# A four-layer hybrid decoder trunk on eight cores: the second half's q, k, v beside the first attention, p's weights outside the weight ring, the longer attentions begun behind norm 1, and every other relu squared on ScalarE

## The chip, the cores and the metric

The kernel runs on the 8 cores of one Trainium2 chip, one sequence of the batch on each core; the cores don't exchange data. The time is the device time of the slowest core in microseconds. The matrix engine is TensorE (PE in the profile, its weight loads PEld), VectorE is DVE, ScalarE is ACT, GpSimd is POOL (here it issues the weight transfers), SyncE is SP (it issues those of the activations).

## The reference

Each of four layers works on h of 2048 positions by 1024 channels:

```python
hn = rms_norm(h, norm1_g[i])
proj = hn @ w_in[i]                                   # 1024 -> 2816
a_b, a_c, a_h, q, k, v, c_u, c_v = jnp.split(proj, split_idx, axis=-1)
y_a = a_b * short_conv(a_c * a_h, conv_w[i])
q = rms_norm(q.reshape(bsz, s_len, ATTN_HEADS, HEAD_DIM), q_norm_g[i])
k = rms_norm(k.reshape(bsz, s_len, ATTN_HEADS, HEAD_DIM), k_norm_g[i])
y_b = stick_breaking_attention(q, k, v)               # 8 heads x 64, strictly causal
y_c = spatial_gating(gelu(c_u), gelu(c_v), sgu_norm_g[i], sgu_w[i], sgu_b[i])
h = h + jnp.concatenate([y_a, y_b, y_c], axis=-1) @ w_out[i]
f = jnp.square(jax.nn.relu(rms_norm(h, norm2_g[i]) @ w_ff1[i]))   # 1024 -> 4096
h = h + f @ w_ff2[i]
gate = jax.nn.sigmoid(rms_norm(h, norm3_g[i]) @ w_ple_gate[i])
h = h + gate * (p[i] @ w_ple_proj[i])
```

The attention's weights are exp(log_beta + suffix), where suffix sums log_sigmoid(-z) over the later keys.

## The kernel before

Channels lie on partitions, positions in the free dimension. A sequence is worked in two halves (`hf` 0 and 1) of 1024 positions, each in two blocks `j` of 512. H holds one half of h in float32; the other waits in memory (`hd`). XN holds the normed half in bf16, QY, K and V hold both halves, F holds 16 of the 32 chunks of the hidden layer.

Each engine has a program of its own, written out by hand in the same order of work; semaphores tie them. The stages of a layer and half are: `inproj` (q and k in 16 groups of 8 matmuls with one statistics matmul each, then the SGU and convolution parts, then v), `attention`, `tail` (output projection `out`, norm 1, `ff1` and `ff2` in two halves `fh`, squares for norm 2) and `gate` (gate, projection of p, norms). In the tail a chunk of `ff1` is one group of 8 matmuls; ScalarE takes its relu from PSUM into FT, VectorE squares FT into F, and `ff2` reads F.

An attention works through pairs of heads, query blocks of 512 and key windows of 256, in steps: 24 for the first half and 56 for the second, of which each query block's first is only half as wide (8 in either). A step has two rounds of scores in the same two PSUM banks (0 and 1), so the second round waits for the exponential of the first (L947); VectorE forms two terms of the pair (L1175, L1181), ScalarE takes a logarithm (L957), TensorE sums it in banks 2 and 3, ScalarE takes the exponential of the sums (L964), VectorE multiplies (L1188), TensorE adds the values up in bank 4.

From the second attention on, the tail of the half before runs beside the attention: the tail's TensorE program is a generator that yields behind each matmul, and `attention` takes a share of a total (`MM_BESIDE`, 1040 of about 1176) at three places of each step (7, 4 and 9 twentieths). The tail's groups then use only banks 5, 6 and 7. ScalarE and VectorE follow: at each of these places they do the tail's groups that TensorE has reached by then (`reached`). The first attention (layer 0, half 0) has nothing beside it, and `inproj(0, 1)` follows it.

Weights go through a ring of six slots (`wlist`, `NSLOT`), loaded by POOL in the order of use; a slot is loaded when the last matmul that uses its present content is done. p's weights (`proj`) are the last entry of each gate stage and so take the slot of one of the last `ff2` weights; they are used right behind the first gate group (L594). Lines that the change and the prediction touch: `qk_groups`, the inner `qk_stat` and `qk_end` (the statistics of a q/k group and their inverse root), L1088 (scaling q or k), L1024 (scaling xn), L848 (relu), L1050 (its square), L824 (squares for the norms), L426 (weight loads).

## Time and profile before

| | us |
|---|---|
| timed, three runs: median (lowest, highest) | 4136.48 (4133.03, 4610.45) |
| profiled execution | 4153.99 |
| its span, slowest core (4) | 4152.4 |
| its spans on the eight cores | 4128.7 to 4152.4 |
| TensorE busy (share of the span) | 3833.1 (92%) |
| VectorE busy | 2730.5 (66%) |
| ScalarE busy | 2166.9 (52%) |
| p's weights, L594's waits for them, eight | 42.1 |

Most executions of this kernel agree within 0.3%; the highest of the three timed ones is a disturbed one. TensorE's busy time is modelled at its ends, so a stretch can show it busy without it being at its peak. The other engines' shares are averages over stages with different limits.

### The profile page before, as it was taken

To read this page: it belongs to the slowest core of one execution; us is meant where nothing else is said; L and a number is where in the kernel's file an instruction comes from. 1 tells how busy PE (TensorE), PEld (TensorE's weight loads), DVE (VectorE), ACT (ScalarE), POOL (GpSimd) and SP (SyncE) were. 2 spreads that over 40 slices of the span, in tenths; PEclk is the share of its full clock that TensorE was granted. 3 is DMA by queue.
4 is the path that set the end of the run, shared out by engine and by line. 5 is a ranking of instruction groups with operands and counts; after the bars stand their busy time and mean duration, and the time that the engine had idled before them with its cause. 6 is when DMAs were issued, how large, how long until landed. Compare 5 with 4: busy or idle time off the path is not lost.

```text
span 4152.4 us, 57989 instructions; the slowest of 8 cores (4128.7 to 4152.4 us)
## 1 busy us (share of the span) xinstructions
PE 3833.1 (92%) x19072; PEld 1677.7 (40%) x19072; DVE 2730.5 (66%) x3472; ACT 2166.9 (52%) x2988; POOL 369.3 (9%) x429
## 2 busy tenths in 40 slices
PE   7569999999998999989999989999999898999899
PEld 3224333354444433335444533334444353334344
DVE  4655888656555788855665588866656568885434
ACT  4464667455436566744544466746444547673312
POOL 1000000010111000001010100010111010001110
PEclk9668999999999999999999999999999999999999
DMA  8215335494558433376455833357545753435754
GB/s 153 23 43 55 41 42 58 49 156 54 63 67 148 52 41 42 51 121 97 54 65 77 140 40 44 42 66 142 64 57 65 136 70 38 51 41 98 116 73 91
DMA packets 468879, 303.54 MB, mean 73 GB/s; under 512 B 7920, under 2 KB 426992, under 8 KB 468592
## 3 DMA queue, kind: packets, MB, share of 16 engines
q0 software_dynamic: 428816, 222.62, 44.7%
q1 hardware_dynamic: 39776, 77.21, 6.4%
q8 instruction: 166, 2.72, 0.3%
q14 instruction: 121, 0.99, 0.1%
HBM read 488.84 MB, written 33.55 MB: 126 GB/s over the span
## 4 chain that ended last, share of the span: by engine, by line
PE 70%; DVE 12%; ACT 10%; issue 5%; DMA 2%; ACTq 0%; DVEq 0%; SPq 0%; POOLq 0%
PE PS L519 32%; PE PS L574 16%; ACT e L947 7%; PE PS L714 4%; DVE e L1175 4%; DVE u L1181 3%; PE PS L678 3%; DVE xn L1024 3%; PE PS L553 2%; PE PS L752 2%; PE PS L530 2%; PE PS L729 2%; PE PS L718 2%; PE PS L739 2%; PE PS L594 1%
## 5 line engine op out<-in xcount | busy, mean ns | idle before, releaser
L519 PE MATMUL PS<-xn,W 128*128 128x512 bf16 x7168 | 1711.0, 386 | 27.8 <-DVE qy L1088 16.9
L519 PEld LDWEIGHTS PS<-xn,W 128*128 128x128 bf16 x7168 | 695.3, 99 | 876.0 <-issue 157.9
L574 PE MATMUL PS<-f,W 128*128 128x512 bf16 x4096 | 945.0, 380 | 3.4 <-DVE qy L1195 1.9
L947 ACT ACTIVATE e<-PS 128x1024 f32<-128x1024 f32 (+1 forms) x640 | 596.6, 932 | 373.9 <-PE PS L718 247.3
L1188 DVE TENSOR_TENSOR e<-e,dm 128x1024 bf16<-128x1024 f32 (+1 forms) x640 | 685.6, 1113 | 61.4 <-ACT dm L964 61.3
L1175 DVE SCALAR_TENSOR_TENSOR e<-e 128x1024 f32<-128x1024 f32 (+1 forms) x320 | 357.9, 1118 | 353.1 <-ACT e L947 352.8
L574 PEld LDWEIGHTS PS<-f,W 128*128 128x128 bf16 x4096 | 387.5, 98 | 473.7 <-issue 45.3
L1030 DVE TENSOR_TENSOR h<-h,PS 128x512 f32<-128x512 f32 x384 | 257.4, 683 | 299.3 <-PE PS L574 242.5
L1050 DVE TENSOR_TENSOR f<-FT 128x512 bf16<-128x512 f32 x512 | 342.1, 688 | 148.4 <-ACT FT L848 148.4
L426 POOL DMA_DIRECT2D W<-w_ff x256 | 223.8, 876 | 2425.7 <-PE PS L519 1187.8
L848 ACT ACTIVATE FT<-PS 128x512 f32<-128x512 f32 x512 | 304.4, 594 | 244.0 <-PE PS L519 234.3
L957 ACT ACTIVATE l<-u 128x1024 bf16<-128x1024 f32 (+1 forms) x320 | 310.1, 969 | 224.1 <-DVE u L1181 223.5
L964 ACT ACTIVATE dm<-PS 128x1024 bf16<-128x1024 f32 (+1 forms) x320 | 300.1, 938 | 241.5 <-PE PS L729 238.7
L714 PE MATMUL PS<-qy,k 64*128 64x512 bf16 (+1 forms) x1280 | 246.2, 378 | 162.8 <-ACT e L947 155.7
L1181 DVE TENSOR_TENSOR u<-e 128x1024 f32<-128x1024 f32 (+1 forms) x320 | 358.0, 1119 | 34.4 <-DVE e L1175 1.4
L1024 DVE SCALAR_TENSOR_TENSOR xn<-h,vec,r 128x512 bf16<-128x512 f32 x384 | 260.0, 747 | 67.5 <-ACT r L836 67.3
L824 ACT ACTIVATE xn<-h 128x512 bf16<-128x512 f32 x256 | 159.0, 624 | 275.2 <-DVE h L1030 275.2
L714 PEld LDWEIGHTS PS<-qy,k 64*128 64x128 bf16 x1280 | 68.5, 94 | 429.4 <-issue 429.4
L752 PE MATMUL PS<-e,v 128*64 128x512 bf16 (+1 forms) x1280 | 194.2, 384 | 6.5 <-DVE e L1188 6.4
L729 PE MATMUL PS<-l,cB 128*128 128x512 bf16 (+1 forms) x640 | 188.1, 378 | 1.1 <-ACT l L957 1.1
L426 POOL DMA_DIRECT2D W<-w_in x88 | 77.2, 880 | 816.1 <-PE PS L609 467.1
L1065 DVE TENSOR_TENSOR FT<-FT,PS 128x512 f32<-128x512 f32 x128 | 87.4, 683 | 90.7 <-PE PS L594 65.6
(75 smaller groups left out, 2636.6 us busy)
## 6 DMA issues: line engine op xcount, KB each, us to landing
W<-w_ff POOLq DMA_DIRECT2D x256, 512.0 KB, 7.2
W<-w_in POOLq DMA_DIRECT2D x88, 512.0 KB, 11.3
hd<-h SPq DMA_DIRECT2D x12, 2048.0 KB, 13.2
h<-hd SPq DMA_DIRECT2D x12, 2048.0 KB, 19.9
h<-x SPq DMA_DIRECT2D x8, 2048.0 KB, 17.8
W<-w_out POOLq DMA_DIRECT2D x32, 512.0 KB, 9.3
W<-w_ple_gate POOLq DMA_DIRECT2D x32, 512.0 KB, 10.3
out<-h SPq DMA_DIRECT2D x16, 512.0 KB, 2.9
```

The costliest lines, as they stand in the source:

```text
L426: e.dma_start(out=wview(i), in_=src).then_inc(sems[slot], up(slot, *key, n=16))
L519: ins = e.matmul(bk, wv[:, i, oc * 128:(oc + 1) * 128], XN[:, i, js(j)], start=i == 0, stop=i == 7)
L574: ins = e.matmul(bk, wv[:, i % 8, (o % 2) * 128:(o % 2 + 1) * 128], F[:, i, js(j)], start=i == 0, stop=i == 15)
L714: ins = e.matmul(PS[:, hh, c0:512], K[rows, hp, wi * 256 + r:wi * 256 + r + 255:2], QY[rows, hp, tt * 512 + c0:(tt + 1) * 512], start=True ...
L848: e.activation(out=t1, in_=banks_of["ff1", l, hf, fh, j, fc], func=AF.Relu).then_inc(sems["relu"], up("relu", l, hf, fh, j, fc))
L947: e.activation(out=e_of(t, r)[:, :, c0:512], in_=PS[:, 0:2, c0:512], func=AF.Exp).then_inc(sems["ez"], up("ez", l, hf, t, r))
L957: e.activation(out=L2[:, t % 2, :, c0:512], in_=U[:, :, c0:512], func=AF.Ln, bias=1.0).then_inc(sems["lp"], up("lp", l, hf, t))
L1024: ins = e.scalar_tensor_tensor(out=XN[:, c, js(j)], in0=H[:, c, js(j)], scalar=vcol(l, (V_G1, V_G2, V_G3)[n] + c), in1=R[:], op0=ALU.mult, ...
L1050: e.tensor_tensor(out=F[:, fc, js(j)], in0=t1, in1=t1, op=ALU.mult).then_inc(sems["fb"], up("fb", l, hf, fh, j, fc))
L1175: e.scalar_tensor_tensor(out=eb, in0=ea, scalar=1.0, in1=eb, op0=ALU.add, op1=ALU.mult).then_inc(sems["eg"], up("eg", l, hf, t))
L1181: e.tensor_tensor(out=U[:, :, c0:512], in0=ea, in1=eb, op=ALU.add).then_inc(sems["eu"], up("eu", l, hf, t))
L1188: e.tensor_tensor(out=a_of(t, r)[:, :, c0:512], in0=e_of(t, r)[:, :, c0:512], in1=Dm[:, :, c0:512], op=ALU.mult).then_inc(sems["am"], up(" ...
```

## The change

Five things are done, and one comes with them.

1. The first attention (layer 0, half 0) gets work beside it: norm 1 of the second half, its 16 q/k groups with their statistics, and v (344 yields, `MM_FIRST`, spread over its 24 steps). `inproj` is split into `in_qk`, `in_rest` and `in_v` for this; behind the attention only `in_rest(0, 1)` is left. Beside the attention a q/k group takes bank 5 or 6, and the statistics and the norms take bank 7. The weights of this stage are loaded in the new order.
2. p's weights leave the ring. They are loaded into YC's half, ahead of the first gate weight, on a semaphore of their own (`pw`).
3. For the attentions of the second half (56 steps) TensorE first runs `MM_LEAD` = 176 matmuls of the tail alone: the output projection, norm 1 and four groups of ff1. The attention starts behind them and gets 864 of them beside it instead of 1040.
4. In the tails of the first half (beside these same attentions) the relu of every odd chunk is squared by ScalarE (`act_squares`) instead of VectorE.
5. The first block of x is loaded in four pieces with semaphores of their own, and the norm of its second block is moved behind the first q/k groups.

With the split, VectorE's scaling of a q/k group stands in the order of its statistics (`qks`) and no longer of the group itself (`qk`), in all layers.

```diff
@@ qk_groups
+        if l == 0:
+            for c in range(8):
+                yield ("sq", 0, 0, c)
+            yield ("norm", 0, 0)
+            for q in range(4):
+                yield ("xn", 0, 0, q)
+            for c in range(6):
+                yield ("sq", 0, 1, c)
+        prev = None
         for j in range(2):
             for g in range(4):
                 for oc in range(2):
                     n = g * 2 + oc
                     yield ("qk", j, g, oc)
-                    if j == 0 and l > 0:
+                    if prev:
+                        yield ("qks",) + prev
+                    prev = (j, g, oc)
+                    if j == 0:
...
+        yield ("qks",) + prev
@@ constants
+        def act_squares(hf, fc):
+
+            return hf == 0 and fc % 2 == 1
...
+        MM_LEAD = 16 * 8 + 2 * 8 + 4 * 8
+
+        MM_FIRST = 16 * 2 + 2 * 8 + 8 * 3 + 16 * 9 + 8 * 16
@@ POOL, ahead of the first gate weight
+                    e.dma_start(out=YC[:, :, hf * 1024:(hf + 1) * 1024], in_=kpn(wp_d[l])).then_inc(sems["pw"], up("pw", l, hf, n=16))
@@ SP
-            load_x(0, 0, "x")
+            for q in range(4):
+                e.dma_start(out=H[:, 2 * q:2 * q + 2, js(0)], in_=cpt(x_d[q * 256:(q + 1) * 256, gs(0, 0)])).then_inc(
+                    sems["xl%d" % q], up("xl%d" % q, n=16))
@@ TensorE, gate
-                        wp = weights("proj", l, hf)
+                        w.wait_ge("pw", l, hf)
@@ TensorE, in_qk
+                    beside = len(ring["of"]) == 3
                     if g[0] == "qk":
...
+                        bk = bank_of(("qk", l, hf, j, gi, oc), ("qk", l, hf, j, gi, oc), 5 + oc if beside else None)
                         w.wait_ge("xn", l, hf, 0, j, 3)
+                        yield from xn_group(bk, wv, oc, j, "qk", l, hf, j, gi, oc)
+                    elif g[0] == "qks":
+                        _, j, gi, oc = g
+                        b2 = bank_of(("qks", l, hf, j, gi, oc), ("lnk", l, hf, j, gi, oc), 7 if beside else None)
+                        w.wait_ge("sqk", l, hf, j, gi, oc)
+                        e.matmul(b2, blockones, BT[:, n % 4, :], start=True, stop=True).then_inc(
+                            sems["mm"], up("mm", "qks", l, hf, j, gi, oc))
                         n += 1
+                        yield
@@ the order of the stages, the same on all engines
             inproj(0, 0)
-            attention(0, 0, None, [0], 0)
-            inproj(0, 1)
+            done = [0]
+            dense = itertools.chain(in_qk(0, 1, done), in_v(0, 1, done))
+            attention(0, 0, dense, done, MM_FIRST)
+            for _ in dense:
+                pass
+            in_rest(0, 1)
...
-                        attention(al, ah, dense, done, MM_BESIDE)
+                        if hf == 0:
+                            for m in range(MM_LEAD):
+                                if m == MM_LEAD - 40:
+                                    ring["of"] = [5, 6, 7]
+                                next(dense)
+                            reached[l, "lead"] = done[0]
+                        attention(al, ah, dense, done, MM_BESIDE - (MM_LEAD if hf == 0 else 0))
@@ ScalarE, tail
+                        if act_squares(hf, fc):
...
+                            w.wait_ge("relu", l, hf, fh, j, fc)
+                            e.activation(out=F[:, fc, js(j)], in_=t1, func=AF.Square).then_inc(sems["fa"], up("fa", l, hf, fh, j, fc))
@@ VectorE, in_qk
-                    elif g[0] == "qk":
+                    elif g[0] == "qks":
                         _, j, gi, oc = g
                         w.wait_ge("rk", l, hf, j, gi, oc)
```

## Rows read from the trace of the kernel before

**Rows 1.** Cores: span and mean granted TensorE clock, an early and the latest.

```profile
core 0: 4128.7 us, clock 0.969
...
core 4: 4152.4 us, clock 0.962
```

**Rows 2.** Waits of TensorE over the span: us in total, times, longest us.

```profile
PE PS L714 <- ACT e L947: 155.7, 168, 4.8
...
PE PS L594 <- DMA W<-w_ple_proj: 42.1, 8, 6.6
...
PE PS L519 <- DVE qy L1088: 16.9, 6, 2.8
```

**Rows 3.** Busy time by stretches: PE, PEld, DVE, ACT, POOL, clock, DMA share, GB/s.

```profile
117.30:261.50 144.20, 78.73 (x318) 23.12 (x319) 94.10 (x97) 78.83 (x93) 1.70 (x2) 0.60 0.06 8
261.50:383.30 121.80, 109.66 (x531) 54.39 (x529) 59.44 (x94) 54.15 (x92) 7.98 (x10) 0.77 0.49 74
...
300.00:400.00 100.00, 98.08 (x505) 50.80 (x503) 45.74 (x78) 39.48 (x64) 9.61 (x11) 0.81 0.56 64
...
884.70:920.40 35.70, 35.70 (x225) 19.57 (x225) 23.86 (x49) 11.77 (x20) 3.85 (x5) 1.00 0.62 74
1385.40:1756.60 371.20, 346.73 (x1713) 136.40 (x1714) 316.59 (x343) 252.70 (x310) 26.94 (x32) 0.99 0.34 43
...
3937.00:3993.00 56.00, 56.00 (x262) 25.37 (x260) 11.41 (x18) 0.60 (x1) 6.12 (x7) 1.00 0.55 67
```

**Rows 4.** Timeline of one full step: start us, us, engine, line, operation [idle before].

```profile
1553.03 1.01 ACT L947 ACTIVATE e<-PS 128x1024 f32<-128x1024 f32 x1
...
1554.18 0.39 PE L714 MATMUL PS<-qy,k 64*128 64x512 bf16 x2 [0.20 <-ACT e L947]
...
1554.67 1.02 ACT L947 ACTIVATE e<-PS 128x1024 f32<-128x1024 f32 x1 [0.63 <-PE PS L714]
...
1555.80 1.22 DVE L1175 SCALAR_TENSOR_TENSOR e<-e 128x1024 f32<-128x1024 f32 x1 [1.01 <-ACT e L947]
...
1558.50 1.06 ACT L957 ACTIVATE l<-u 128x1024 bf16<-128x1024 f32 x1 [1.13 <-DVE u L1181]
...
1559.46 1.01 ACT L947 ACTIVATE e<-PS 128x1024 f32<-128x1024 f32 x1
```

**Rows 5.** Timeline, ScalarE's first exponentials of steps of a long attention.

```profile
1386.52 0.60 ACT L947 ACTIVATE e<-PS 128x512 f32<-128x512 f32 x1 [1.19 <-PE PS L718]
...
1475.03 1.02 ACT L947 ACTIVATE e<-PS 128x1024 f32<-128x1024 f32 x1
...
1669.90 0.58 ACT L947 ACTIVATE e<-PS 128x512 f32<-128x512 f32 x1
...
1676.48 1.02 ACT L947 ACTIVATE e<-PS 128x1024 f32<-128x1024 f32 x1 [1.18 <-PE PS L718]
...
1683.20 1.00 ACT L947 ACTIVATE e<-PS 128x1024 f32<-128x1024 f32 x1
```

**Rows 6.** Timeline, a relu between the two exponentials of a step.

```profile
1664.27 0.59 ACT L848 ACTIVATE FT<-PS 128x512 f32<-128x512 f32 x1
```

**Rows 7.** Groups by line: shapes, count, busy us, mean ns, idle before.

```profile
L1024 DVE SCALAR_TENSOR_TENSOR xn<-h,vec,r 128x512 bf16<-128x512 f32 x384 | 260.0, 747 | 67.5 <-ACT r L836 67.3 <-DVE vec L1214 0.2
...
L824 ACT ACTIVATE xn<-h 128x512 bf16<-128x512 f32 x256 | 159.0, 624 | 275.2 <-DVE h L1030 275.2
...
L1088 DVE SCALAR_TENSOR_TENSOR qy<-PS,vec,f 128x512 bf16<-128x512 f32 x64 | 47.9, 750 | 90.2 <-ACT f L883 90.2
```

**Rows 8.** Timeline, TensorE behind the first gate group of one gate stage.

```profile
2250.63 1.01 PE L594 MATMUL PS<-ya,W 128*128 128x512 bf16 x2 [5.04 <-DMA W<-w_ple_proj]
...
2251.44 3.42 PE L519 MATMUL PS<-xn,W 128*128 128x512 bf16 x8
```

**Rows 9.** Timeline of VectorE: its first work, and xn in an input projection.

```profile
26.91 0.15 DVE L1213 TENSOR_SCALAR vec<-vec 128x1 f32<-128x1 f32 x1 [26.91 <-DMA mask<-cst]
...
2302.72 5.38 DVE L1024 SCALAR_TENSOR_TENSOR xn<-h,vec,r 128x512 bf16<-128x512 f32 x8
```

More of the change, by code:

```diff
@@ L1 @@
 import contextlib
+import itertools
 import numpy as np
@@ L625, in inproj, with in_v @@
                         n += 1
+                        yield
                     elif g[0] == "norm":
-                        for _ in norm_group(l, hf, *g[1:]):
-                            pass
-                qk_stat(*prev, n - 1)
+                        yield from norm_group(l, hf, *g[1:], 7 if beside else None)
+                    else:
+                        for _ in range(2 if g[0] == "sq" else 3):
+                            yield
+                    done[0] += 1
+            def in_v(l, hf, done):
+                wv0 = weights("in", l, hf, 7)
+                wv1 = weights("in", l, hf, 8)
+                for tb in range(8):
+                    bk = bank_of(("v", l, hf, tb), ("vv" if tb % 2 == 0 else "va", l, hf, tb))
+                    t0 = tb // 2 * 256 + tb % 2
+                    for q, wv in enumerate((wv0, wv1)):
+                        for kc in range(8):
+                            ins = e.matmul(bk[:, q * 256:(q + 1) * 256], XN[:, kc, t0:t0 + 255:2], wv[:, kc, :], start=kc == 0, stop=kc == 7)
+                            if q == 0 or kc < 7:
+                                yield
+                    ins.then_inc(sems["mm"], up("mm", "v", l, hf, tb))
+                    yield
+                    done[0] += 1
@@ L669, in inproj @@
                             ins.then_inc(sems["mm"], up("mm", "sgu", l, hf, tb2))
-                wv0 = weights("in", l, hf, 7)
-                wv1 = weights("in", l, hf, 8)
-                for tb in range(8):
-                    bk = bank_of(("v", l, hf, tb), ("vv" if tb % 2 == 0 else "va", l, hf, tb))
-                    t0 = tb // 2 * 256 + tb % 2
-                    for q, wv in enumerate((wv0, wv1)):
-                        for kc in range(8):
-                            ins = e.matmul(bk[:, q * 256:(q + 1) * 256], XN[:, kc, t0:t0 + 255:2], wv[:, kc, :], start=kc == 0, stop=kc == 7)
-                    ins.then_inc(sems["mm"], up("mm", "v", l, hf, tb))
+            def inproj(l, hf):
+                for _ in in_qk(l, hf, [0]):
+                    pass
+                in_rest(l, hf)
+                for _ in in_v(l, hf, [0]):
+                    pass
             def attention(l, hf, dense, done, total):
@@ L688, in advance @@
                 def advance(t, s):
-                    if dense:
-                        goal = share(t, s, n, total)
-                        while placed[0] < goal:
-                            next(dense)
-                            placed[0] += 1
+                    goal = share(t, s, n, total)
+                    while placed[0] < goal:
+                        next(dense)
+                        placed[0] += 1
                     reached[l, hf, t, s] = done[0]
@@ L754, in values @@
                     ins.then_inc(sems["pav"], up("pav", l, hf, t))
-                if dense:
-                    ring["of"] = [5, 6, 7]
+                ring["of"] = [5, 6, 7]
                 for t in range(n + 2):
@@ new lines, in in_qk, with in_v, in_rest @@
+                    done[0] += 1
+                    yield
+            def in_v(l, hf, done):
+                for tb in range(8):
+                    if tb % 2 == 1:
+                        w.wait_ge("mm", "v", l, hf, tb)
+                        e.copy(V[:, hf * 8 + tb, :], banks_of["v", l, hf, tb]).then_inc(sems["va"], up("va", l, hf, tb))
+                    done[0] += 1
+                    yield
+            def in_rest(l, hf):
+                qk = [g[1:] for g in qk_groups(l) if g[0] == "qk"]
@@ L935, in follow @@
                 def follow(t, s):
-                    if dense:
-                        while done[0] < reached[l, hf, t, s]:
-                            next(dense)
+                    while done[0] < reached[l, hf, t, s]:
+                        next(dense)
                 def exp_scores(t, r):
@@ L979, in act_prog @@
             inproj(0, 0)
-            attention(0, 0, None, [0])
-            inproj(0, 1)
+            done = [0]
+            dense = itertools.chain(in_qk(0, 1, done), in_v(0, 1, done))
+            attention(0, 0, dense, done)
+            for _ in dense:
+                pass
+            in_rest(0, 1)
             for l in range(L):
@@ L987, in act_prog @@
                     if al < L:
+                        if hf == 0:
+                            while done[0] < reached[l, "lead"]:
+                                next(dense)
                         attention(al, ah, dense, done)
@@ L1091, in inproj, with in_v, in_rest @@
                         n += 1
+                    done[0] += 1
+                    yield
+            def in_v(l, hf, done):
+                for tb in range(8):
+                    if tb % 2 == 0:
+                        w.wait_ge("mm", "v", l, hf, tb)
+                        e.tensor_copy(V[:, hf * 8 + tb, :], banks_of["v", l, hf, tb]).then_inc(sems["vv"], up("vv", l, hf, tb))
+                    done[0] += 1
+                    yield
+            def in_rest(l, hf):
                 if hf == 0:
@@ L1166, in follow @@
                 def follow(t, s):
-                    if dense:
-                        while done[0] < reached[l, hf, t, s]:
-                            next(dense)
+                    while done[0] < reached[l, hf, t, s]:
+                        next(dense)
                 def pair_terms(t):
@@ L1217, in dve_prog @@
             inproj(0, 0)
-            attention(0, 0, None, [0])
-            inproj(0, 1)
+            done = [0]
+            dense = itertools.chain(in_qk(0, 1, done), in_v(0, 1, done))
+            attention(0, 0, dense, done)
+            for _ in dense:
+                pass
+            in_rest(0, 1)
             for l in range(L):
@@ L1225, in dve_prog @@
                     if al < L:
+                        if hf == 0:
+                            while done[0] < reached[l, "lead"]:
+                                next(dense)
                         attention(al, ah, dense, done)
```

144 lines of the change are left out of this document (72 added, 72 removed), and 2 rows, old and new, of the table SEMS.

## The prediction

> **What bounds the kernel.** First the cores: they end 23.7 us apart, the late ones with the lower mean clock [rows 1]. All sums below are made on core 4, the slowest: 4152.4 us span in an execution of 4153.99 us. The three timed runs have a median of 4136.48 us, 17.5 us under it. Core 4 shows a granted clock of 0.81 between 300 and 400 us [rows 3], and the timed median lies nearer to the early cores' span, so I add the changes to 4136.5.
>
> TensorE is busy 92% of the span, so the next question is what its idle time waits for [rows 2]: the exponential of the attention loop, the projection weights of p, and the scaled q or k that frees a PSUM bank. Busy matmul time is modelled; the rate of a stretch with nothing but dense matmuls is better: 56.00/262 = 0.214 us for each one [rows 3]. I use that as the price of a dense matmul.
>
> By stage [rows 3]: the first attention has nothing beside it, 144.2 us for 24 steps. A long attention (56 steps) runs beside the tail, 371.2 us. The stretch of the input projection without q, k and v takes 35.7 us.
>
> Inside a long attention, look at one step link by link [rows 4]. The exponential of round 0 starts at 1553.03, TensorE starts the scores of round 1 1.15 later, the second exponential 0.49 after it, VectorE 1.13 later, ScalarE's logarithm 2.70 later (behind two VectorE operations, the first 1.23), and the next step's first exponential 0.96 after that: 6.43 us in all. The chain closes on itself, and TensorE waits for it (0.20). So a full step is bound by this latency, with its 18 dense matmuls hidden in it. The short steps, those that open a query block, are not: from 1669.90 to 1676.48 (6.58) ScalarE waits 1.18 for TensorE [rows 5]. They are filled by the fixed share of matmuls placed in each step. One step in seven is short.
>
> **The change, part by part.**
>
> *Lead of 176 matmuls ahead of each long attention.* They leave the steps (1040 to 864 placed matmuls, 18.2 to 15.2 a step) and run alone: 176 x 0.214 = 37.6 us. What do the steps give back? A full step nothing, since the chain stays 6.43. Of the short ones seven lose 3.0 x 0.214, about 0.7 us each with the switch between kinds: 4.9 us. (The first has a start of its own.) The disturbances of the output projection and norm 1 go: from 1386.52 to 1475.03, twelve steps, 88.5 us [rows 5], where two short, two that follow a short one (6.72, from 1676.48 to 1683.20, with mask matmuls in the chain) and eight full steps would take 4.74 + 6.45 + 13.44 + 51.44 = 76.1. That is 12.4 us, in the steps in which VectorE scales xn ahead of the attention's work. Against that, the eight scalings of norm 1's second half now come with the first steps, VectorE 8 x 0.75 [rows 7], about 4 us of it seen, and TensorE waits about 1 us for the scaled first half. Sum: 37.6 + 4 + 1 - 4.9 - 12.4 = +25.3 us a layer. The matmuls left behind the attention are as many as before (136). The cover is gone for the lead, that is the whole point: 37.6 us of matmuls that filled the chain's gaps.
>
> *Odd relus squared on ScalarE.* 30 in each long attention. VectorE is not in its full step's way (it idles 1.01 us before the first pair term [rows 4]), so its relief is worth nothing. ScalarE gets a square of 0.62 [rows 7] right behind a relu. Between the two exponentials of a step there is room for a relu alone: it starts at 1664.27 and takes 0.59 [rows 6], and the second exponential is due 0.14 after its end. By the shares (7 of 20) about 10 of the 30 fall there and push the chain by 0.5 each; the rest fall in idle time of about half a microsecond and cost 0 to 0.2. I take +5 us a layer; bounds 0 (all hidden) and 30 x (0.62 + 0.1) = 21.6. Both parts: +30.3 a layer, four layers, **+121**.
>
> *q, k, v of the second half beside the first attention.* Removed: the stretch from 261.5 us on is 121.8 us long and keeps only its 35.7 us at full clock [rows 3]. Removed 86 us. Added to the first attention: ScalarE 16 squares, 16 times a logarithm, an exponential and a square (about 0.6 each [rows 7]), 44 us with the copies; VectorE 16 + 16 operations of 0.75, 27 us. Neither fills its engine, but the order does harm. Only banks 5, 6 and 7 are free, so the q/k group n+2 must wait until VectorE has scaled group n, and that comes right behind the statistics of n. In 13 of the 14 such places the statistics have only just been issued. TensorE then stands with the attention's matmuls queued behind it, ScalarE does two operations of inverse root after its own attention work, VectorE 0.75 after its own. By place in the step: between the two score rounds about 3 us (5 places), ahead of the sums 3 us (4), ahead of the values 4 us (4, and once more for the first v group): 14 + 12 + 20 = 46 us. The norms' squares and scalings: 10. So 86 - 56 = **-30** us. Bounds: the bank waits wholly hidden, -76; and nothing gained, 0.
>
> *p's weights outside the ring.* TensorE waits 42.1 us in eight places [rows 2]; one of them is 5.04 us long [rows 8], as the ring's slot came free only at the end of ff2, and the eight matmuls behind it take 3.42 us, where 8 x 0.214 = 1.7 and a fifth of a microsecond to drain would do. VectorE, which is busy without a pause through the gate stage, starts earlier by the same amount, so nothing else takes the wait's place. 42.1 + 8 x 1 = 50, so **-50**; bounds -42 and -56. POOL issues as many transfers as before; the new one goes ahead of the first gate slot, long before use.
>
> *q/k order on VectorE.* The scaling of q/k now follows the statistics, so xn of the second half, 5.38 us [rows 9], goes before the third q scaling and not after it, some 2.9 us earlier. TensorE's wait for a scaled q, 16.9 us in six places [rows 2], is due to it: **-12**; bounds 0 and -17.
>
> *x in four loads; first norm.* VectorE's first work waits for the mask at 26.91 [rows 9], which is queued behind both x loads; earlier squares reach nothing. 0; bounds -4 and +2 (the second norm's matmuls move behind q's start).
>
> Sum: 4136.5 + 121 - 30 - 50 - 12 = 4165.5. I forecast **4165 us**, 0.7% more.
>
> A rule of the Trainium skill (TensorE: Matmul & The Clock Gate, Seeing it yourself) speaks against denser work: with three cores of a die in dense matmuls the die's clock goes to 13/16 and stays there while the load lasts. The trace has that level, 0.81 from 300 to 400 us [rows 3], but not its lasting: the long stage at 1385 us runs at 0.99 under the same load.
>
> **Rivals.**
> (A) TensorE bounds the long attention after all. It is busy 346.7 of 371.2 us [rows 3], which speaks for it; the 6.43 us that don't change with 18 or 19 matmuls speak against it. Then the lead costs nothing and the disturbances go, -10 a layer: 4136.5 - 40 - 30 - 50 - 12 = 4004 us, faster by 3.2%. 12%.
> (B) The three banks cost nearly nothing, since statistics and scaling end in the attention's own waits: the first attention gains 75: 4120. 15%.
> (C) Slower: every square on ScalarE adds its whole 0.72 us to the chain, as relu, square and sums pile up ahead of the logarithm; 21.6 instead of 5 a layer, +66: 4231. It decides from about 18 us a layer on (+2% is 4219). For it: ScalarE starts the next exponential with no gap behind the logarithm [rows 4]. Against: it idles 1.13 us before that. 10%.
> (D) The wait for p's weights only moves to VectorE's backlog, and 10 of 50 us remain: 4205. 5%.
> (E) The 0.81 clock comes once more in a newly dense stretch. Once costs 23.7 us between cores [rows 1]: 4189. 8%.
> My own forecast: 50%, its own range 4125 to 4205.
>
> **Range.** Leaving out (A) and the upper part of (C), the term bounds and the other cases give 4080 to 4225. A measurement of this kernel tells 2% (83 us) from no change. Faster by over 2%: (A), 12%. Slower: (C) and a first attention that gains nothing, 11%. Within: 77%.
>
> **What would show it.** Right: 56 steps of a long attention in about 355 us with full steps still 6.43 to 6.6, and 37 to 40 us of output projection alone ahead of them; the first attention at 190 to 210 us with TensorE waiting for qy/k scalings; no wait of L594's successor for a weights transfer; VectorE's xn ahead of the third q scaling. Wrong: full steps of clearly less than 6.43 (A); a first attention near 155 us (B); second exponentials that wait behind squares in most steps (C).

## The result, and the profile after

The changed kernel takes 4182.92 us (the profiled execution) and 4179.51 us, against 4136.48 and 4133.03 before: 1.0112 times the time before, 95% interval 1.0069 to 1.0156. The forecast was 4165 us, range 4080 to 4225. So the sum came near, but its terms did not all: one has the wrong sign, another was put at nothing and cost 8.9 us, and others made up for them. Executions in which a whole die had a lower mean granted clock, such as those of 4554.03 and 4384.49 us of the changed kernel, are left out here and below.

The cores, span and mean granted clock (the first and the slowest; compare [rows 1]):

```profile
core 0: 4169.1 us, clock 0.986
...
core 5: 4181.4 us, clock 0.984
```

They lie 12.3 us apart, where before they lay 23.7. TensorE's waits over the whole span, us in total, times, longest (compare [rows 2]):

```profile
PE PS L748 <- ACT e L1011: 222.1, 224, 3.3
...
PE PS L543 <- DVE qy L1163: 28.6, 7, 8.0
...
PE PS L543 <- DVE k L1163: 20.7, 6, 4.4
...
PE PS L641 <- DVE qy L1163: 15.8, 7, 2.4
```

The wait for p's weights has left the list. The wait for the exponential has grown from 155.7 to 222.1 us, and two rows that are new, for a scaled q and a scaled k (28.6 and 20.7), come wholly from the first attention.

Busy time by stretches (the columns of [rows 3]): the first attention, what is left of the projection behind it, one lead, the long attention behind that lead, and that whole stage, from the first matmul of the output projection to the last of ff2:

```profile
127.20:343.70 216.50, 135.14 (x587) 50.46 (x588) 117.87 (x132) 117.00 (x164) 5.12 (x6) 0.77 0.17 35
343.70:388.80 45.10, 41.38 (x264) 22.38 (x262) 30.10 (x51) 13.78 (x21) 5.25 (x6) 1.00 0.40 47
...
1389.30:1429.30 40.00, 38.41 (x178) 17.01 (x177) 17.46 (x27) 14.99 (x25) 5.25 (x6) 1.00 0.66 79
1429.30:1788.00 358.70, 309.66 (x1544) 119.93 (x1544) 282.34 (x285) 256.74 (x318) 22.73 (x26) 0.99 0.29 36
1389.30:1827.40 438.10, 386.09 (x1898) 153.43 (x1896) 318.24 (x335) 281.63 (x357) 32.90 (x38) 0.99 0.37 46
```

The long attention is 358.7 us long, beside 371.2 before [rows 3], and its lead 40.0; the matmuls are the same, 1898 in the whole stage. The same whole stage before, and the first attention with all of the second projection (118.3 to 368.9 us) on the early core 0 of before:

```profile
1385.90:1796.90 411.00, 385.65 (x1894) 153.14 (x1892) 335.21 (x367) 262.85 (x324) 31.54 (x37) 0.99 0.38 48
...
118.30:368.90 250.60, 170.01 (x840) 72.92 (x854) 153.35 (x191) 132.67 (x184) 10.44 (x13) 0.73 0.25 41
```

Cutting both spans at the same instructions (first score matmul; then the first output-projection matmul and the last ff2 matmul of each of the eight stages) accounts for the whole difference between core 0 of before (4128.7 us) and core 5 of after (4181.4 us):

| stretch | forecast | before | after | difference |
|---|---|---|---|---|
| start to the first attention | 0 | 118.3 | 127.2 | +8.9 |
| first attention to the output projection | -30 | 250.6 | 261.6 | +11.0 |
| four long stages | +121 | 1648.2 | 1751.3 | +103.1 |
| six gates with the next projection, and the last two gates | -62 | 912.5 | 841.2 | -71.3 |
| four short stages | 0 | 1199.1 | 1200.1 | +1.0 |
| sum | +29 | 4128.7 | 4181.4 | +52.7 |

(The times of the two kernels give +46; the 52.7 is an early core against the slowest.)

**The steps.** ScalarE's exponentials in a step with a square, in a full step, and in a short step (start us, us, operation):

```profile
1441.71 1.01 ACT L1011 ACTIVATE e<-PS 128x1024 f32<-128x1024 f32 x1
1442.62 0.59 ACT L893 ACTIVATE FT<-PS 128x512 f32<-128x512 f32 x1
1443.30 0.63 ACT L903 ACTIVATE f<-FT 128x512 bf16<-128x512 f32 x1
1443.83 1.01 ACT L1011 ACTIVATE e<-PS 128x1024 f32<-128x1024 f32 x1
1448.67 1.03 ACT L1011 ACTIVATE e<-PS 128x1024 f32<-128x1024 f32 x1
...
1488.25 1.01 ACT L1011 ACTIVATE e<-PS 128x1024 f32<-128x1024 f32 x1
1489.89 1.02 ACT L1011 ACTIVATE e<-PS 128x1024 f32<-128x1024 f32 x1
1494.68 1.01 ACT L1011 ACTIVATE e<-PS 128x1024 f32<-128x1024 f32 x1
...
1611.00 0.58 ACT L1011 ACTIVATE e<-PS 128x512 f32<-128x512 f32 x1
1616.71 1.02 ACT L1011 ACTIVATE e<-PS 128x1024 f32<-128x1024 f32 x1 [1.17 <-PE PS L752]
```

From 1488.25 to 1494.68 is 6.43 us, to the hundredth what [rows 4] gave, with three matmuls fewer in the step on average. The short step fell from 6.58 [rows 5] to 5.71. With a square between them the two exponentials are 2.12 us apart, not 1.64, and the step is 6.96.

**The first attention.** VectorE, TensorE and ScalarE around one bank wait:

```profile
225.07 1.22 DVE L1271 TENSOR_TENSOR u<-e 128x1024 f32<-128x1024 f32 x1
226.21 0.74 DVE L1163 SCALAR_TENSOR_TENSOR k<-PS,vec,f 128x512 bf16<-128x512 f32 x1
227.21 1.01 PE L543 MATMUL PS<-xn,W 128*128 128x512 bf16 x2 [4.38 <-DVE k L1163]
229.30 2.77 PE L543 MATMUL PS<-xn,W 128*128 128x512 bf16 x6
229.65 1.02 ACT L1028 ACTIVATE dm<-PS 128x1024 bf16<-128x1024 f32 x1 [4.32 <-PE PS L763]
```

VectorE sits in the attention's own operation until 226.29, then scales k; TensorE, which had stood 4.38 us, can write the bank; the attention's sums are queued behind those matmuls, and ScalarE waits 4.32 us for them. The attention's own next step is late by the wait. The clock has a part too: over the first attention the granted clock is 0.77 on average, between its levels of 1.2 and 2.4 GHz, and the six matmuls from 229.30 on, where it is 0.53, take 2.77 us; eight take 1.89 in a dense stretch at full clock, as in the gate below.

**The start**, VectorE's first work, TensorE behind norm 1 and at the second norm's xn:

```profile
29.44 0.15 DVE L1303 TENSOR_SCALAR vec<-vec 128x1 f32<-128x1 f32 x1 [29.44 <-DMA mask<-cst]
...
35.76 6.08 PE L543 MATMUL PS<-xn,W 128*128 128x512 bf16 x16 [13.81 <-DVE xn L1099]
...
54.11 0.38 PE L641 MATMUL PS<-f,cB 128*128 128x512 bf16 x1 [2.21 <-DVE qy L1163]
```

On this core VectorE starts 2.5 us later than the 26.91 of [rows 9], but the cores differ by as much: over the eight cores the mask lands at 26.24 to 28.02 us before (mean 27.2) and at 26.78 to 29.44 after (mean 28.1), so about 1 us of the 8.9 is the mask's. The other 8 us lie behind the first q matmul: from there to the last q/k statistics TensorE takes 32.8 us on core 0 of before and 40.9 here. The first 16 matmuls take 6.08 us instead of 4.43, the second norm's matmuls now stand among the q groups, and its eight scalings hold up the scaling of the third q group (2.21 us of TensorE).

**A gate**, TensorE behind the first group (compare [rows 8]):

```profile
2266.33 1.89 PE L543 MATMUL PS<-xn,W 128*128 128x512 bf16 x8 [0.16 <-DVE xn L1099]
2268.05 0.59 PE L620 MATMUL PS<-ya,yc 128*128 128x512 bf16 x2
```

No wait of 5.04 us, and the next eight gate matmuls, at 2268.48, take 1.89 instead of 3.42.

**An input projection behind a gate**, TensorE where it waits for a scaled q, in before and in after:

```profile
2308.91 3.38 PE L519 MATMUL PS<-xn,W 128*128 128x512 bf16 x8 [2.82 <-DVE qy L1088]
```

```profile
2321.65 0.38 PE L641 MATMUL PS<-f,cB 128*128 128x512 bf16 x1 [2.21 <-DVE qy L1163]
2321.88 1.89 PE L543 MATMUL PS<-xn,W 128*128 128x512 bf16 x8
```

The wait has not gone. It has moved from a q/k group to a statistics matmul and fallen from 2.82 to 2.21 us; over the kernel 16.9 us in six places became 15.8 in seven. What changed more is what follows it: eight matmuls take 1.89 us and not 3.38.

### The profile page after: what moved, and what is told of

Its sections match the earlier page's. It is cut to its first block, busy times and chain, and to the rows that moved or that the text cites. A ratio compares the mean times of both kernels' runs of the same rounds, so it can differ in the third digit from the quotient of the medians.

```text
span 4181.4 us, 58012 instructions; the slowest of 8 cores (4169.1 to 4181.4 us)
## 1 busy us (share of the span) xinstructions
PE 3782.4 (90%) x19072; PEld 1665.3 (40%) x19072; DVE 2661.1 (64%) x3344; ACT 2237.3 (54%) x3116; POOL 369.1 (9%) x429
## 4 chain that ended last, share of the span: by engine, by line
PE 64%; DVE 14%; ACT 12%; issue 8%; DMA 1%; ACTq 0%; DVEq 0%; SPq 0%
PE PS L543 29%; PE PS L600 13%; ACT e L1011 9%; DVE e L1265 5%; DVE u L1271 4%; PE PS L577 4%; PE PS L748 3%; DVE xn L1099 3%; PE PS L662 2%; PE PS L554 2%; PE PS L786 2%; PE PS L763 2%; PE PS L752 2%; PE PS L773 1%; PE PS L677 1%
## 5 line engine op out<-in xcount | busy, mean ns | idle before, releaser
L543 PE MATMUL PS<-xn,W 128*128 128x512 bf16 x7168 | 1705.5, 383 | 78.2 <-DVE qy L1163 28.6
L543 PEld LDWEIGHTS PS<-xn,W 128*128 128x128 bf16 x7168 | 686.5, 98 | 904.1 <-issue 163.6
L600 PE MATMUL PS<-f,W 128*128 128x512 bf16 x4096 | 954.6, 380 | 2.0 <-DVE qy L1285 1.9
L748 PE MATMUL PS<-qy,k 64*128 64x512 bf16 (+1 forms) x1280 | 240.4, 368 | 226.0 <-ACT e L1011 222.1
L1129 DVE TENSOR_TENSOR f<-FT 128x512 bf16<-128x512 f32 x384 | 259.0, 687 | 168.3 <-ACT FT L893 168.2
L763 PE MATMUL PS<-l,cB 128*128 128x512 bf16 (+1 forms) x640 | 182.4, 368 | 1.3 <-ACT l L1021 1.3
L773 PE MATMUL PS<-l,cB 128*128 128x512 bf16 (+1 forms) x512 | 141.3, 358 | 0.0
## 6 DMA issues: line engine op xcount, KB each, us to landing
hd<-h SPq DMA_DIRECT2D x12, 2048.0 KB, 13.3
```

Of the source, the lines that this page charges most:

```text
L543: ins = e.matmul(bk, wv[:, i, oc * 128:(oc + 1) * 128], XN[:, i, js(j)], start=i == 0, stop=i == 7)
L600: ins = e.matmul(bk, wv[:, i % 8, (o % 2) * 128:(o % 2 + 1) * 128], F[:, i, js(j)], start=i == 0, stop=i == 15)
L748: ins = e.matmul(PS[:, hh, c0:512], K[rows, hp, wi * 256 + r:wi * 256 + r + 255:2], QY[rows, hp, tt * 512 + c0:(tt + 1) * 512], start=True ...
```

## The experiments

Ratios are to the kernel before on the same chip, with 95% intervals. "Clean cores" are those without a stretch of low granted clock; before they lie at 4127 to 4133 us. The executions of before beside e5 to e8 took 4142.4 to 4154.0 us, against 4134 to 4138 beside the others, so those four ratios are some 0.003 lower than they would be against the others; their own times are given too.

### e1: p's weights alone

```diff
-            wlist.append((("proj", l, hf), kpn(wp_d[l]), 2))
+                    e.dma_start(out=YC[:, :, hf * 1024:(hf + 1) * 1024], in_=kpn(wp_d[l])).then_inc(sems["pw"], up("pw", l, hf, n=16))
```

> The kernel before with one thing changed: p's weights are loaded outside the ring, into YC, ahead of the first gate weight. Theory (the wait of 5 us in each of eight gate stages simply goes, and the slow matmuls behind it with it): no TensorE wait for p's weights is left (42.1 us before), the stretch from the last ff2 matmul to the end of the gate stage is 6 to 7 us shorter in each of the eight, in all -45 to -56 us, ratio 0.986 to 0.989. Rival (VectorE, busy without a pause in the gate stage, is the bound and takes the wait over): at most -10 us, ratio 0.997 to 1.000, with new TensorE waits for VectorE at the start of the input projections.

Measured 0.9891 (0.9871 to 0.9910); clean cores 4072 to 4077. The gates with the next projections take 854.6 us instead of 912.5: -57.9, just beyond the forecast's bound of -56. TensorE at the gate that [rows 8] shows:

```profile
2215.21 1.89 PE L517 MATMUL PS<-xn,W 128*128 128x512 bf16 x8 [0.16 <-DVE xn L1022]
```

The wait went nowhere else. This is the largest gain of the change.

### e2: the lead alone

```diff
+                        if hf == 0:
+                            for m in range(MM_LEAD):
+                                if m == MM_LEAD - 40:
+                                    ring["of"] = [5, 6, 7]
+                                next(dense)
+                        attention(al, ah, dense, done, MM_BESIDE - (MM_LEAD if hf == 0 else 0))
```

> The kernel before with one thing changed: 176 matmuls of the tail run alone ahead of each long attention, 864 beside it. Theory (a full step is a latency chain of 6.43 us and gets no shorter with fewer matmuls beside it): full steps stay at 6.43, short ones go from 6.4 to 5.7, the long stages grow by 19 to 25 us each, ratio 1.018 to 1.024. Rival (TensorE bounds the long attention, and what the stage lost in the changed kernel is the squares' doing): steps of about 5.8 us, ratio 0.99 to 1.00.

Measured 1.028 (1.0244 to 1.0315); clean cores 4211 to 4217, +83.5, which is 1.020; the ratio of the slowest cores is higher as cores 0 to 3 had a stretch at 0.81. The three later long stages take 434.2, 436.6 and 434.0 us instead of 411.0, 414.0 and 410.6 on core 4 of before: +23.1 each, forecast 25.3; all four together take 1737.7 us on core 4 of e2 and 1648.2 on core 0 of before, +22.4 each. The steps (ScalarE):

```profile
1500.99 1.01 ACT L954 ACTIVATE e<-PS 128x1024 f32<-128x1024 f32 x1
...
1507.42 1.01 ACT L954 ACTIVATE e<-PS 128x1024 f32<-128x1024 f32 x1
...
1628.79 0.58 ACT L954 ACTIVATE e<-PS 128x512 f32<-128x512 f32 x1
...
1634.50 1.02 ACT L954 ACTIVATE e<-PS 128x1024 f32<-128x1024 f32 x1 [1.17 <-PE PS L719]
```

Full 6.43, short 5.71: the matmuls that were taken out of a full step had cost nothing there. Rival A is out.

### e3: the squares alone

```diff
+                        if act_squares(hf, fc):
...
+                            w.wait_ge("relu", l, hf, fh, j, fc)
+                            e.activation(out=F[:, fc, js(j)], in_=t1, func=AF.Square).then_inc(sems["fa"], up("fa", l, hf, fh, j, fc))
```

> The kernel before with one thing changed: in the tails of the first half every odd relu is squared on ScalarE instead of VectorE. Theory (only a square that falls between the two exponentials of a step lengthens it, by 0.47 us; VectorE is not in the chain's way): +3 to +6 us a long stage, ratio 1.002 to 1.006, steps of 6.90 among those of 6.43. First rival (VectorE limits the ff1 part of the stage, so its relief of 22 us a stage pays): ratio 0.993 to 0.998. Second rival (each square adds its whole length): ratio 1.015 to 1.021.

Measured 1.006 (1.004 to 1.008); clean cores +8, or 1.002; the four long stages 1655.3 us instead of 1648.2, 1.8 us each, below the 3 to 6 expected. A step that is hit, and the short step behind it (ScalarE):

```profile
1646.32 1.00 ACT L960 ACTIVATE e<-PS 128x1024 f32<-128x1024 f32 x1
...
1647.90 0.63 ACT L862 ACTIVATE f<-FT 128x512 bf16<-128x512 f32 x1
1648.44 1.00 ACT L960 ACTIVATE e<-PS 128x1024 f32<-128x1024 f32 x1
...
1653.21 0.58 ACT L960 ACTIVATE e<-PS 128x512 f32<-128x512 f32 x1
...
1659.35 1.02 ACT L960 ACTIVATE e<-PS 128x1024 f32<-128x1024 f32 x1 [0.90 <-PE PS L722]
```

The step that is hit takes 6.89 us: the mechanism is the forecast's. It is not met in fewer places either. In each long stage of this core 12 squares start between the two exponentials of a step, and, counted from exponential to exponential, 13 to 17 of 55 steps are over 0.12 us longer than the same steps of core 0 of before, 3.9 to 6.3 us in all. But 6 to 8 others are shorter, by 2.0 to 3.3 us: the short step above takes 6.14 us, in before 6.58 [rows 5]. So the squares cost about what was forecast, and something gave part of it back. VectorE does fewer squares there; that this is the reason was not tested by itself. Rival C is out. e2 and e3 together, 89.5 + 7.1 us, are nearly the +103 of the whole change.

### e4: p's weights and the q/k order, nothing else

```diff
-            return hf == 0 and fc % 2 == 1
+            return False
...
-            attention(0, 0, dense, done, MM_FIRST)
...
+            attention(0, 0, iter(()), [0], 0)
+            inproj(0, 1)
...
-                        attention(al, ah, dense, done, MM_BESIDE - (MM_LEAD if hf == 0 else 0))
+                        attention(al, ah, dense, done, MM_BESIDE)
```

With the old start, and the new place of norm 1 among the q groups of (0,1).

> The changed kernel without its work beside the first attention, its lead, its squares on ScalarE and its new start; what is left of the change is p's weights outside the ring and VectorE's scaling of q and k in the order of the statistics. Theory: what p's weights alone give, and -1.5 to -3 us more in each of six input projections as xn of the second block is scaled earlier: in all -55 to -72 us, ratio 0.983 to 0.987; the TensorE wait for a scaled q (16.9 us in six places before) falls below 8. Rival (the order is worth nothing, as the wait for the scaled q only turns into one for xn): the ratio of p's weights alone, 0.986 to 0.989.

Measured 0.9848 (0.9828 to 0.9867); clean cores -63.5. From the first attention's start to the output projection 257.0 us instead of 250.6: the new place of the norm costs 6.4 us (e9 has the same parts without it, and 250.4). The wait for a scaled q was expected to fall below 8 us and is 15.6, at the statistics.

### e5: the change without the work beside the first attention

```diff
-            attention(0, 0, dense, done, MM_FIRST)
-            for _ in dense:
-                pass
-            in_rest(0, 1)
+            attention(0, 0, iter(()), [0], 0)
+            inproj(0, 1)
```

> The changed kernel with one part undone: the first attention has nothing beside it and the second half's whole input projection follows. Theory (what made the first attention longer, 143 to 216 us between its first and last scores, is TensorE standing for a PSUM bank until VectorE has scaled the q or k group two before, and this costs all that the shorter stretch behind it gains): the first attention is back at 143 to 145 us, from its start to the first output projection 250 to 258 us against 261.6, so the kernel is 4 to 12 us faster than the changed one, ratio to the kernel before 1.008 to 1.011. Rival (the work beside the first attention is a gain after all, as forecast, and something else cost): ratio 1.015 to 1.025.

Measured 1.0077 (1.0053 to 1.0101), 4178.0 to 4180.9 us, where the change has 1.0112, 4179.5 and 4182.9. The stage takes 254.2 us, with the work beside it 261.6. So the part that was forecast at -30 is a loss: +7.4 against its own control, +11.0 against before; the 3.6 between come with the norm's new place (6.4 by e4). By whole times the loss is smaller, about 2 us: as means of eight cores the stage is 6.7 us shorter than with the change, but the gates and their projections take 845.2 us against 840.1. The reason stays open.

### e6: the change with the old start

```diff
-            for q in range(4):
-                e.dma_start(out=H[:, 2 * q:2 * q + 2, js(0)], in_=cpt(x_d[q * 256:(q + 1) * 256, gs(0, 0)])).then_inc(
+            load_x(0, 0, "x")
...
+        first = l == 0 and hf == 0
+        if first:
+            for j in range(2):
+                for c in range(8):
+                    yield ("sq", 0, j, c)
+                yield ("norm", 0, j)
+                for q in range(4):
+                    yield ("xn", 0, j, q)
```

Both norms of (0,0) stand ahead of its q and k again.

> The changed kernel with one part undone: x's first block in one load again, and in the first half's projection both norms come first again. Theory (the mask that VectorE's first work waits for lands 2.5 us later behind five loads of x, TensorE then stands 13.8 us, runs its first 16 matmuls slowly, and the scalings of the second block hold up the statistics): the first attention starts at 118 us and not at 127, ratio to the kernel before 1.008 to 1.010. Rival (the late start is chance of that execution's transfers): start at 124 us or later.

Measured 1.0084 (1.0053 to 1.0115), 4175.9 to 4185.8 us, so in the whole time the gain doesn't show clearly. The first attention starts at 120.8 us, not 127.2 (means of the eight cores 119.4 and 125.6, before 117.5), later than the 118 expected. VectorE's first work, and a stretch of the q/k groups:

```profile
28.16 0.15 DVE L1307 TENSOR_SCALAR vec<-vec 128x1 f32<-128x1 f32 x1 [28.16 <-DMA mask<-cst]
```

```profile
44.00:57.00 13.00, 13.00 (x51) 5.44 (x50) 4.08 (x6) 9.38 (x17) 0.00 (x0) 0.81 1.00 263
```

So 6.4 us of the 8.9 are back, and the 2.5 left are the clock's: cores 0 to 3 of this execution were at 0.81 for 15.1 us from about 43.7 us on, and there five groups of eight matmuls take 2.27 us instead of 1.89 and two take 2.17, 2.5 us in all. Cores 4 to 7 had 5.1 us of it and start the attention at 117.1 to 118.8 us, as before does (116.6 to 118.3). The 28.16 us of the mask lie within the scatter of the cores (here 26.82 to 28.16).

### e7: six empty places behind each q/k statistics

```diff
                         yield ("qks",) + prev
+                        if (l, hf) == (0, 1):
+                            yield ("gap",)
...
+                        for _ in range({"sq": 2, "gap": 6}.get(g[0], 3)):
```

> The changed kernel with six empty places put behind every statistics matmul beside the first attention (they hold no matmul, they only move the next q or k group on by about a third of a step; the share for each step grows from 13.8 to 17.4 places). Theory (TensorE stands for the bank because the group that wants it comes right behind the statistics): the waits for scaled q and k beside the first attention (L543 and L641 by L1163) fall by half and the first attention is 15 to 30 us shorter than its 216. Rival (ScalarE and VectorE are simply full, the waits only name it): 5 us shorter or less.

Measured 1.0038 (1.0016 to 1.0059), 4162.4 and 4164.8 us. The stage falls from 261.6 to 242.0 us. TensorE's waits in the first attention:

```profile
PE PS L545 <- DVE k L1165: 21.0, 6, 4.3
PE PS L545 <- DVE qy L1165: 15.7, 6, 4.0
```

Only the place of the matmuls moved, and 19.6 us went, more than the 12.6 that left these two rows (49.3 to 36.7, a quarter and not the half that was expected). That supports the bank waits as the cause, since the attention's work is queued behind each. The granted clock of the stage rose too, from 0.81 to 0.83 (0.86 in e8); its part of the gain was not separated.

### e8: v groups between the q/k groups

```diff
+                            if oc == 1:
+                                yield ("v", j * 4 + g)
+                            else:
+                                yield ("gap",)
```

Real work in place of every second gap: a v group, in bank 7.

> As the one with the empty places, but behind every second statistics matmul stands a v group of 16 matmuls (in bank 7) in place of the empty ones, so that v is done among q and k and not behind them. Theory: v's matmuls cover the inverse root and the scaling; the waits fall by half or more and the first attention is 20 to 40 us shorter than 216, below the one with empty places alone. Rival (bank 7, shared by statistics and v, becomes the new wait, for ScalarE's and VectorE's copies): no shorter than with the empty places.

Measured 0.9992 (0.9976 to 1.0008), 4140.0 to 4149.2 us: the stage takes 225.1 us, 36.5 less than with the change as made. TensorE's waits in the first attention:

```profile
PE PS L667 <- ACT f L958: 12.1, 7, 2.3
PE PS L548 <- DVE qy L1177: 7.4, 3, 3.3
PE PS L548 <- DVE k L1177: 4.7, 2, 3.1
```

The waits for scaled q and k fall from 49.3 to 12.1 us; 12.1 come back as a wait for bank 7, which now serves v and statistics alike. With this order the part gives nearly the gain that was forecast for it: 225.1 - 250.6 = -25.5, forecast -30.

### e9 and e10: the gains without the losses

```diff
-        first = l == 0 and hf == 0
+        first = l == 0
```

(Against e4.) e9 is e4 with both norms ahead of q and k in (0,1) too, as before (`first` says where that is). e10 adds e8's order of the first attention, with the old start; neither has the lead or the squares.

> Only p's weights outside the ring and VectorE's q/k scaling in the order of the statistics, with both norms ahead of q in both halves of the first layer as before (the kernel with these two parts had left norm 1 of the second half among the q groups, and its second projection took 6.6 us more than before). Theory: 5 to 7 us less than with that, ratio 0.982 to 0.985. Rival (the difference lay in the order of the scalings, not in the norm's place): the same 0.985.

Measured 0.9833 (0.9814 to 0.9853), 4064.4 to 4066.9 us; the stage is back at 250.4. Against e1 the q/k order is worth 7.3 us in the gates with their projections (847.3 against 854.6), some 12 by the clean cores' spans (4056 to 4065 against 4072 to 4077). Forecast 12. The wait for a scaled q is still 13.4 us, against 17.6 in e1.

> The two parts that gain (p's weights, q/k order), the old start, and beside the first attention the version with v among q and k; no lead, no squares on ScalarE. Theory (the stage sums add up): from the first attention's start to the first output projection about 225 us against 250 before, so another 20 to 27 us, ratio 0.976 to 0.981. Rival (gains beside the first attention come back as waits in the long stage that follows): ratio 0.983 or more.

Measured 0.978 (0.9752 to 0.9809), 4043.7 and 4044.4 us. Busy time of the whole stretch, in e9 and in e10:

```profile
117.40:367.80 250.40, 169.93 (x840) 72.85 (x854) 153.33 (x191) 132.90 (x184) 10.41 (x13) 0.75 0.26 41
```

```profile
119.10:348.70 229.60, 161.34 (x853) 71.37 (x854) 151.97 (x191) 130.00 (x184) 11.23 (x13) 0.86 0.27 45
```

### e11 and e12: the opposite of the lead

If a full step is latency and the lead costs because it takes matmuls out of it, then matmuls put in should be free until the chain is full. Both take e10 and place more of the tail's matmuls in the 56 steps, 1096 and 1136 instead of 1040 (19.2 and 19.9 a step against 18.2).

```diff
-                        attention(al, ah, dense, done, MM_BESIDE)
+                        attention(al, ah, dense, done, MM_BESIDE + (56 if hf == 0 else 0))
```

(e12: 96 for 56.)

> As the one before, and the opposite of the lead: 56 matmuls more are placed beside each long attention (1096 in place of 1040) and 56 fewer stand behind it. Theory (a full step is a chain of 6.43 us with 0.2 us of TensorE idle in it, a short step is bound by TensorE): full steps stay below 6.55, each long stage gets 5 to 9 us shorter, in all -20 to -36 us against the one before. Rival (TensorE is full in every step): full steps become 0.2 us longer and the stage stays as long, within 2 us.

Measured 3997.3 and 4000.9 us beside 4134.5 to 4135.2 of before, about 0.967 (two executions, so without an interval). The four long stages take 1600.4 us instead of e10's 1648.5, 12.0 each, and 56 matmuls alone are 56 x 0.214 = 12.0: on balance they cost nothing in the steps. That is more than the 5 to 9 expected. In the third long stage the steps take 371.1 us together instead of 370.7, though the steps within 0.03 us of 6.43 fall from 33 to 23: the others grow a little, and the longest ones, beside the output projection and norm 1, get shorter (the longest 10.34 instead of 11.24).

> As the one with 1096 matmuls beside each long attention, with 1136. Theory (18 matmuls leave 0.2 us of TensorE idle in a full step, so with 19.9 on average TensorE takes the step over): full steps go from 6.43 to about 6.65, which costs some 8 us a stage and gives back the 8.5 us that 40 matmuls fewer behind it save; the time stays within 10 us of the one with 1096, ratio 0.965 to 0.970. Rival (the chain of 6.43 us still sets every full step): another 6 to 8 us less a stage, ratio 0.959 to 0.962.

Measured 0.9626 (0.9606 to 0.9647), 3979.1 to 3981.0 us in three executions and 4022.5 in the profiled one, where four cores had stretches at 0.81: the fastest version, ahead of both kernels, and between the theory (0.965 to 0.970) and the rival (0.959 to 0.962) of its expectation. Its long stages take 1583.0 us, 4.4 less each for 40 matmuls whose price alone is 8.6. A full step of e12 and the start of the next (ScalarE):

```profile
1625.06 1.01 ACT L1023 ACTIVATE e<-PS 128x1024 f32<-128x1024 f32 x1
...
1631.65 1.00 ACT L1023 ACTIVATE e<-PS 128x1024 f32<-128x1024 f32 x1
1633.45 1.02 ACT L1023 ACTIVATE e<-PS 128x1024 f32<-128x1024 f32 x1 [0.80 <-PE PS L765]
```

This step is 6.59 and ScalarE waits 0.80 us for TensorE between the two exponentials, in before 0.63 [rows 4]: here the matmuls begin to bound the step.

## Why the prediction came out as it did

**Lead, +25.3 a layer: right, a little high.** e2 shows 23.1. The full step stayed at 6.43, and the lead itself took 40.0 us, as forecast. The short steps gave back a little more, 5.71 against the 5.9 that a loss of 0.7 would leave; in the third long stage the time from the first step's exponential to the last's falls from 369.1 to 354.3 us, by 14.8, forecast 13.3 (4.9 + 12.4 - 4).

**Squares, +5 a layer: right in kind, too high in size.** e3 shows 1.8, inside the bounds 0 and 21.6. The count and the push were about right: 12 squares fall between exponentials (forecast 10), and the longer steps add 3.9 to 6.3 us a stage. What failed is the term put at nothing, that relief of VectorE "is worth nothing": other steps, short ones among them, are 2.0 to 3.3 us shorter. Both parts: 103 instead of 121.

**q, k, v beside the first attention, -30: wrong, +11.0, outside its bounds of -76 and 0.** This is the step that failed most, in two terms; the first attention took 216.5 us, where 190 to 210 was to show the forecast right. The removal of 86 us was read from the late core, whose second projection ran at 0.81 for part of its 121.8 us, while the base of the sum, 4136.5, was that of the early cores. On core 0 of before the same stretch is 250.6 - 144.2 = 106.4 us, and 106.4 - 35.7 = 71 could be removed, not 86. And the addition was 72.3 in the attention (216.5 - 144.2) and 9.4 of v and the switch left over behind it (45.1 - 35.7): 81.7, not 56. The mechanism was named rightly, the bank that waits for the scaling with the attention queued behind it, and e7 and e8 bear it out: only the order differs, and 19.6 and 36.5 us go, a part of it by the better clock. Its size was not: the count of places gave 46 us for it, against 49.3 us in the two rows alone, and 60.9 with the other waits of q, k and the norm that TensorE has there. The sum also has no term for the matmuls' own time, though a good part of them ran at the lower of the two clock levels (0.77 granted in the stage). And with the norm's new place inside the stage (6.4 in e4, 3.6 in e5), which the sum had as part of a 10, the bound "nothing gained" was no bound, as a wait also stops the attention's own chain.

**x in four loads, 0, bounds -4 and +2: wrong, +8.9.** The step took the start as bound by the mask alone. That holds only for VectorE's first work, and there the mask came about 1 us later. The other 8 us come behind it, among the q/k groups: moving the second norm there puts its matmuls and scalings in their way. e6 gets 6.4 back, and all of it on the cores that its clock hardly touches.

**p's weights, -50: right, a little low.** e1 shows -57.9, 1.9 beyond the bound.

**q/k order, -12: right in number, not in mechanism.** It is worth 7 to 12 us, but TensorE's wait for a scaled q, to which the step put the gain, did not go: 16.9 us before, 15.8 after; 17.6 in e1, 13.4 in e9. The trace shows the gain mostly in the eight matmuls behind each wait, 1.89 instead of 3.38 us, or 1.5 in each of six places. Both parts together are -71.3 in the change against -62.

**Why the total held.** Against the forecast the two wrong steps bring +41.0 and +8.9, the others -17.9, -9.3 and +1.0: 23.7 us by the table, 14 to 18 by the timed runs (4179.5 and 4182.9 against 4165). The range held because the terms erred to both sides, and not because each was known to that width: that the total came so near is in part luck.

**The rivals.** A: out by e2. B (4120): not as made; e8's order brings 25.5 of its 75 us. C: out by e3. D: out by e1, nothing moved. E: no core of the profiled changed kernel has it, but cores of e1, e2, e6 and e12 do (below).

## What to carry to other kernels

In a loop bound by the latency of its own chain, filler is nearly free until the chain is full: measure the period with two amounts of filler, and if it does not move, put more in, not less. Work placed beside such a loop on an in-order engine must never wait for something that the loop's other engines do after their own work; put other independent work between a producer and the matmul that reuses its bank. Take the base and the removed stretch of a sum from the same core.

## What was not expected of the hardware

The 0.81 clock in the first projection is not a matter of the work alone, and not of the die either: it comes to pairs of cores. In one execution of before, cores 2 to 5 have 0.81 from 300 to 400 us [rows 3] and cores 0, 1, 6 and 7 have 1.00. Core 0, then core 2 of the same die:

```profile
300.00:400.00 100.00, 96.02 (x573) 51.46 (x579) 60.48 (x93) 51.60 (x79) 10.49 (x12) 1.00 0.53 69
```

```profile
300.00:400.00 100.00, 98.07 (x505) 50.88 (x504) 45.59 (x78) 39.23 (x64) 9.64 (x11) 0.81 0.51 60
```

It begins at 290 us and lasts 162 us. The price is 266.6 against 250.6 us for that stage in before, 16 us. The same stretch stands on cores 0 and 1 of e1 and 0 to 3 of e2. Shorter ones, of 15.1 us, come at other times in e5 to e8, and the profiled execution of e12 has 0.81 on cores 2 and 3 in many stretches between 25 and 425 us and on cores 0 and 1 for its last 247 us. None is in the profiles of after, e3, e4, e9, e10 and e11. The rule of the Trainium skill (TensorE: Matmul & The Clock Gate, Seeing it yourself), 13/16 for the whole die once three of its cores run dense matmuls and for as long as they do, fits the level and neither the lasting nor the die: in before the later stages run at 0.98 to 1.00, and two cores of a die have 0.81 while the other two have 1.00. Why some executions have it and others not was not settled; e12's shows that work beside the first attention does not keep it away.
